# Releasing loads by transposes, moving folds and weight casts, and taking Fourier parts first in a merge

## The chip, the cores and the metric

The kernel runs on the 8 cores of one Trainium2 chip. Each core takes two of the 16 sequences, so no core waits for another one. The metric is the device time in microseconds of the slowest core.

## The reference

One encoder layer, with D = 1024, 2048 tokens, 24 attention heads of 64 in three groups (windows 128, 512 and 2048 with dilations 1, 4 and 16), and a Fourier branch of 4 groups of 128 channels:

```python
proj = einsum('bsd,de->bse', x, w_in)            # q, k, v, u_f and two gates
gate_a, gate_f = sigmoid(...), sigmoid(...)
outs, lses = dilated window attention for the three groups, with a bias by relative position
attn = sum(softmax(lses over groups) * outs)      # 512 channels
y_attn = attn @ w_attn_out
y_four = real(fft2(u_f, axes=(1, 3))) @ w_fourier_out
mix = (gate_a * y_attn + gate_f * y_four) @ w_out
h = layer_norm(ALPHA * x + mix)
out = layer_norm(ALPHA * h + square(relu(h @ w_up + b_up)) @ w_down + b_down)
```

Inputs and output are float32. The matmuls take bfloat16.

## The kernel before

Each of the five engines has an instruction stream written out by hand; semaphores order them. A core goes through its two sequences one after the other, each in five stages.

**Load.** SyncE loads x in 16 tiles of 128 tokens into three buffers (`xs`); a buffer is loaded again when the transposes of its tile are done (`xtr`). TensorE transposes a tile into two PSUM banks (line 303), ScalarE copies one half into `xT` and VectorE the other, and TensorE projects V for the tile before (line 318). In the first sequence the Fourier input weights are multiplied out behind tile 6 (`fourier_weight`). Then come the projections q and k of the first head pair (line 330). GpSimd queues the weights, which are cast to bfloat16 by the transfer: `wv`, `wqk`, the table of biases `tab`, the second `wv`, the second `wqk`, and in the first sequence `wft`. Ahead of x, SyncE loads six constants and writes two vectors to `row_s`, with 4 bytes at a time.

**Attention.** 12 groups k (4 head pairs times 3 dilations, `PAIRS`) of 8 or 4 steps. In a step TensorE makes scores (line 387) for the next step, some dense tiles (projections for later groups, at the end the Fourier input `ab`, line 363), and then the product with V (line 411); ScalarE takes exponentials, VectorE multiplies by the table (line 875) and adds the results into `acc` (lines 822, 823). After a head pair's third group SyncE sends the denominators through DRAM (`den_s`, `rd`, `rden_s`, `rbc`), and VectorE multiplies `acc` by the reciprocals (`product`, line 855). GpSimd loads `wqk` two groups ahead and between them casts weights of the later stages from float32 to bfloat16 in DRAM (`cast_weight`, 17 of them, in the first sequence alone). In the last group VectorE folds x with its mirror image into `xeo` (`fold`, lines 904 and 908), which the `ab` tiles need.

**Fourier.** TensorE transforms over tokens in two halves, VectorE builds `reft` from sums and differences (lines 921, 922), takes the last reciprocals, and makes the last eight products. ScalarE waits for the last of these (line 697) before it copies the Nyquist column; SyncE then moves `nyq` into two rows of `reft`.

**Merge.** For 8 blocks of 128 channels and 4 blocks of 512 tokens: two gates (8 matmuls each, line 476), then attention part and Fourier part (4 matmuls each, line 487); ScalarE takes the sigmoid, VectorE multiplies and adds. GpSimd loads `wg` a block ahead and casts more weights.

**MLP.** Four blocks of 512 tokens: output projection and first norm, 32 tiles up (line 522), then down in two halves (line 527), second norm and store. SyncE loads `wup` two chunks ahead and `wdn` into five buffers, in the order in which it is written there: a wait in that stream holds all that follows.

Of the kernel before, what the change touches and what calls it, by code (L numbers as in the profile page):

```python
# [14 lines left out]
D = 1024  # L15
# [41 lines left out]
NROW = 8  # L57

# [70 lines left out]
def emit(table):  # L129
# [23 lines left out]
    b2b_d = din("b2b", [128, D])  # L153
    out_d = nc.dram_tensor("out", [NSEQ, S, D], F32, kind="ExternalOutput").ap()
# [34 lines left out]
    wft = at("wft", 50624, BF16, [4, D])  # L189
    wv = at("wv", 67008, BF16, [2, 8, 512])  # L190
# [22 lines left out]
    gts = at("gts", 126656, BF16, [2, 2, 512])  # L213
    t12 = at("t12", 130752, F32, [2, 2, 512])
# [29 lines left out]
    g1a_in, c1_in, row_out = ev("g1a_in"), ev("c1_in"), ev("row_out")  # L244
# [26 lines left out]
    MSL = ((0, 128), (128, 256), (256, 260))  # L271

# [8 lines left out]
    def tensor_program(pe):  # L281
# [54 lines left out]
        def fourier_weight():  # L336
            pe.wait_ge(wft_in.sem, wft_in.at(0))
            pe.wait_ge(cst_in[2].sem, cst_in[2].at(0))
            for dc in range(8):
                for gp in range(2):  # L340
                    key = (dc, gp)
                    bk = take(("wfc",) + key, (a_wfc, key))
                    for j in range(2):
                        ins = pe.matmul(bk[:, j * 129:(j + 1) * 129], wft[:, gp * 2 + j, dc * 128:(dc + 1) * 128],
                                        ccsc[:, 0:129], start=j == 0, stop=True, skip_group_check=True)
                    ins.then_inc(wfc_mm.sem, wfc_mm.tick(key))
# [118 lines left out]
        def merge(s):  # L465
            pe.wait_ge(wao_in.sem, wao_in.at(s))
            pe.wait_ge(wfo_in.sem, wfo_in.at(s))
            pe.wait_ge(d_attn.sem, d_attn.at((s, 3, 7)))
            for dc in range(8):
                pe.wait_ge(wg_in[dc % 2].sem, wg_in[dc % 2].at((s, dc)))  # L470
                for tq in range(4):
                    for af in range(2):
                        key = (s, dc, tq, af)
                        bk = take(("gate",) + key, (a_gate, key))
                        for kc in range(8):
                            ins = pe.matmul(bk[:, :], wg[:, 2 * (dc % 2) + af, kc, :], xT[:, kc, cs512(tq)],  # L476
                                            start=kc == 0, stop=kc == 7)
                        ins.then_inc(gate_mm.sem, gate_mm.tick(key))
# [921 lines left out]
```

## Time and profile before

| | us |
|---|---|
| median of 3 runs | 2398.59 |
| lowest, highest of them | 2388.94, 2399.35 |
| the profiled execution, its time | 2386.85 |
| its span on the slowest core (core 7) | 2385.3 |
| spans of the eight cores | 2355.6 to 2385.3 |
| TensorE busy on that core | 2145.2 |
| VectorE, ScalarE, GpSimd busy | 1069.2, 737.2, 320.8 |

All rows below are of core 7 and count time from the start of its span. A row of the order of time gives start, duration, engine, line, operation, and in brackets the idle time before it with what ended that. A row of waits gives who waited for what, in total, how often, and the longest. A row of issues gives the tensor, the issuing queue, the size and the median time from issue to landing.

### The profile page before, as it was taken

The numbers are of one execution on the slowest core, as the hardware profiler recorded it, in microseconds if no ns is written. First come the engines' busy times: TensorE is split into PE (matmuls) and PEld (weight loads), VectorE is DVE, ScalarE is ACT, GpSimd is POOL, SyncE is SP. The second block draws the span as 40 slices with busy tenths as digits, with TensorE's granted clock in tenths as the row PEclk, the third lists the DMA queues.
The fourth block names the chain that finished last, engine by engine and source line by source line (L and its number), as shares of the span: only waits on it lengthen the run. The fifth ranks groups of instructions, "written<-read, shape, count | busy, mean of one in ns | idle before, by whom it ended". The sixth has DMA issues, their size and how long they took to land.

```text
span 2385.3 us, 33114 instructions; the slowest of 8 cores (2355.6 to 2385.3 us)
## 1 busy us (share of the span) xinstructions
PE 2145.2 (90%) x11282; PEld 1053.1 (44%) x11282; DVE 1069.2 (45%) x1841; ACT 737.2 (31%) x1306; POOL 320.8 (13%) x266
## 2 busy tenths in 40 slices
PE   0799899879979999999958999988998899999997
PEld 0545445434434444444424555553444444444443
DVE  0223566544344545454232237774344455454533
ACT  0354555312222132222203445542222322222220
POOL 0000000000030503223020000000000332230402
PEclk9999999989989999999978999999999999999999
DMA  9544571554645162633437102225113425435152
GB/s 131 140 56 51 77 96 36 130 119 80 89 140 213 60 258 71 221 133 132 151 108 179 18 10 46 46 82 142 28 27 124 178 88 206 147 124 201 65 201 82
DMA packets 55876, 267.48 MB, mean 112 GB/s; under 512 B 10322, under 2 KB 10450, under 8 KB 35804
## 3 DMA queue, kind: packets, MB, share of 16 engines
q1 hardware_dynamic: 42116, 209.26, 25.0%
q0 software_dynamic: 13600, 56.10, 16.3%
q8 instruction: 98, 1.61, 0.3%
q14 instruction: 62, 0.51, 0.1%
HBM read 304.36 MB, written 35.92 MB: 143 GB/s over the span
## 4 chain that ended last, share of the span: by engine, by line
PE 79%; DMA 8%; DVE 5%; another core or an unknown queue 3%; issue 2%; POOL 1%; ACT 1%; SPq 0%; DVEq 0%; POOLq 0%; ACTq 0%
PE bank L527 17%; PE bank L522 15%; PE bank L330 13%; PE bank L476 9%; PE bank L318 7%; PE bank L487 5%; PE bank L497 4%; DMA wup<-wup_s 3%; PE bank L411 2%; PE bank L387 2%; DMA rbc<-rden_s 2%; PE bank L303 1%; DVE st L946 1%; PE bank L508 1%
## 5 line engine op out<-in xcount | busy, mean ns | idle before, releaser
L522 PE MATMUL bank<-h1T,wup 128*128 128x512 bf16 x2048 | 459.4, 387 | 27.3 <-DMA wup<-wup_s 23.4
L527 PE MATMUL bank<-wdn,hidT 128*128 128x512 bf16 x2048 | 447.2, 379 | 0.0
L330 PE MATMUL bank<-xT,wqk 128*128 128x512 bf16 x1536 | 359.6, 382 | 0.0
L522 PEld LDWEIGHTS bank<-h1T,wup 128*128 128x128 bf16 x2048 | 202.6, 99 | 283.0 <-issue 53.8
L1018 DVE TENSOR_SCALAR rr<-bank,pvec 128x512 f32<-128x512 f32 x256 | 191.0, 750 | 267.8 <-PE bank L522 266.3
L527 PEld LDWEIGHTS bank<-wdn,hidT 128*128 128x128 bf16 x2048 | 200.4, 98 | 236.2
L748 ACT ACTIVATE hidT<-rr 128x512 bf16<-128x512 f32 x256 | 161.3, 630 | 308.0 <-DVE rr L1018 307.6
L476 PE MATMUL bank<-xT,wg 128*128 128x512 bf16 x1024 | 234.4, 382 | 23.2 <-DVE attnT L855 23.2
L330 PEld LDWEIGHTS bank<-xT,wqk 128*128 128x128 bf16 x1536 | 141.9, 98 | 175.5 <-issue 19.5
L823 DVE TENSOR_TENSOR acc<-bank,acc 65x512 f32<-65x512 f32 (+2 forms) x154 | 128.8, 871 | 141.2 <-PE bank L411 140.7
L318 PE MATMUL bank<-wv,xT 128*128 128x512 bf16 x768 | 180.7, 386 | 6.5 <-DMA wv<-wv 6.2
L675 ACT ACTIVATE PT<-bank 128x448 bf16<-128x448 f32 (+1 forms) x320 | 165.0, 569 | 44.7 <-PE bank L387 35.6
L937 DVE TENSOR_TENSOR t<-bank,gts 128x512 f32<-128x512 f32 x128 | 88.3, 691 | 199.6 <-PE bank L487 196.7
L476 PEld LDWEIGHTS bank<-xT,wg 128*128 128x128 bf16 x1024 | 100.8, 99 | 145.9 <-issue 27.2
L713 ACT ACTIVATE gts<-bank 128x512 bf16<-128x512 f32 x128 | 76.2, 597 | 247.2 <-PE bank L476 241.4
L1081 POOL TENSOR_TENSOR st<-st,mhalf 128x1 f32<-128x1 f32 x64 | 35.1, 548 | 867.0 <-DVE st L952 867.0
L875 DVE TENSOR_TENSOR PT<-PT,tab 128x448 bf16<-128x448 bf16 (+1 forms) x320 | 125.6, 408 | 28.8 <-ACT PT L675 23.9
L303 PE MATMUL bank<-identf,xs 128*128 128x128 f32 x256 | 38.0, 299 | 99.7 <-DMA xs<-x 99.6
L318 PEld LDWEIGHTS bank<-wv,xT 128*128 128x128 bf16 x768 | 89.1, 120 | 77.6 <-issue 16.3
L497 PE MATMUL bank<-wout,mergedT 128*128 128x512 bf16 x512 | 119.2, 388 | 4.0 <-DVE mergedT L940 4.0
L718 ACT ACTIVATE row<-row,st 128x1024 f32<-128x1024 f32 x32 | 39.8, 1243 | 254.4 <-DVE st L955 254.4
L735 ACT ACTIVATE row<-row,st 128x512 f32<-128x512 f32 x32 | 26.1, 815 | 277.8 <-DVE st L955 277.8
(93 smaller groups left out, 1867.1 us busy)
## 6 DMA issues: line engine op xcount, KB each, us to landing
wup<-wup_s SPq DMA_DIRECT2D x64, 1024.0 KB, 5.9
wdn<-wdn_s SPq DMA_DIRECT2D x64, 1024.0 KB, 7.6
xs<-x SPq DMA_DIRECT2D x32, 512.0 KB, 5.0
row<-x SPq DMA_DIRECT2D x32, 512.0 KB, 7.1
out<-row SPq DMA_DIRECT2D x32, 512.0 KB, 2.7
wqk<-wqk POOLq DMA_DIRECT2D x24, 512.0 KB, 6.4
wup_s<-wup POOLq DMA_DIRECT2D x8, 1024.0 KB, 16.1
rbc<-rden_s SPq DMA_DIRECT2D x32, 256.0 KB, 4.8
```

The lines of the kernel that those rows point to most:

```text
L318: ins = pe.matmul(bk[:, :], xT[:, dc, t0:t0 + 127 * d + 1:d], wv[:, g % 2, dc, :], start=dc == 0, stop=dc == 7)
L330: ins = pe.matmul(bk[:, :], wqk[:, k % 2, which, dc, :], xT[:, dc, cs512(tq)], start=dc == 0, stop=dc == 7)
L476: ins = pe.matmul(bk[:, :], wg[:, 2 * (dc % 2) + af, kc, :], xT[:, kc, cs512(tq)], start=kc == 0, stop=kc == 7)
L487: ins = pe.matmul(bk[:, :], w[:, j, dc * 128:(dc + 1) * 128], y[:, j, cs512(tq)], start=j == 0, stop=j == 3)
L497: ins = pe.matmul(bk[:, :], mergedT[:, dc, tok], wout[:, dc, half * 512:(half + 1) * 512], start=dc == 0, stop=dc == 7)
L522: ins = pe.matmul(bk[:, :], wup[:, n % 2, dc, j * 128:(j + 1) * 128], h1T[:, dc, :], start=dc == 0, stop=dc == 7)
L527: return pe.matmul(bk[:, :], hidT[:, fc, sub * 128:(sub + 1) * 128], wdn[(8 * tq + 4 * half + fc // 8) % 5][:, fc % 8, :], start=fc == 0, ...
L675: act.activation(out=PT[:, n % 2, e2, c0:c1], in_=bank[place[("score",) + key]][:, c0:c1], func=AF.Exp).then_inc(a_exp.sem, a_exp.tick(key))
L748: act.activation(out=hidT[:, fc, :], in_=rr[:, fc % 2, :], func=AF.Square).then_inc(a_sq.sem, a_sq.tick(key))
L823: return dve.tensor_tensor(out=av, in0=sv, in1=av, op=ALU.add)
L875: dve.tensor_tensor(out=p, in0=p, in1=t, op=ALU.mult).then_inc(d_mul.sem, d_mul.tick(key))
L1018: dve.tensor_scalar(out=rr[:, fc % 2, :], in0=bank[place[("up",) + key]][:, :], scalar1=pvec[:, BUP + fc:BUP + fc + 1], scalar2=0.0, op0=A ...
```

## The change

The edits, by stage:

- Load: TensorE projects V three tiles behind the transposes (`XLEAD`), and the Fourier weight is made in eight portions behind tiles 8 to 15. GpSimd issues `wft` after the transposes of tile 2, `wqk`, `tab` and the second `wqk` after those of tile 6, and the second `wv` after the last. SyncE has four constants ahead of x; `row1` (three vectors as 8 rows of 3 x 128) is loaded after tile 3, and `row_s` is written from it after all of x, followed by `g2b` and `b2b`. VectorE waits for `row1` at its beginning.
- Attention: folds 0 to 2 run in the steps of group 10, the others in the first five steps of group 11. Casts: one at k = 1, two at k = 2 and 3, one each at k = 6 and 9 behind a wait for a product of the pair before.
- Fourier and merge: `wfo`, three quarters of `wao` and the first `wg` are issued after the table product of the last step of group 10, the last quarter of `wao` after that of group 11, and the next `wg` and ten casts after the last reciprocals have landed. The first channel block takes four Fourier parts and then four attention parts; `gts` and `t12` have four buffers instead of two.
- MLP: `wdn` chunks are issued every second turn, and the next block's first one ahead of the stores.

```diff
+    def merge_order():
+        for dc in range(8):
+            if dc == 0:
+                for af in (1, 0):
+                    for tq in range(4):
+                        yield dc, tq, af
+            else:
+                for tq in range(4):
+                    for af in range(2):
+                        yield dc, tq, af
...
         def merge(s):
-            pe.wait_ge(wao_in.sem, wao_in.at(s))
-            pe.wait_ge(wfo_in.sem, wfo_in.at(s))
-            pe.wait_ge(d_attn.sem, d_attn.at((s, 3, 7)))
...
+            for dc, tq, af in merge_order():
+                key = (s, dc, tq, af)
+                if tq == 0:
+                    pe.wait_ge(wg_in[dc % 2].sem, wg_in[dc % 2].at((s, dc)))
+                bk = take(("gate",) + key, (a_gate, key))
...
+                if key == (s, 0, 0, 1):
+                    pe.wait_ge(wfo_in.sem, wfo_in.at(s))
+                    pe.wait_ge(d_reft.sem, d_reft.at((s, 1, 1)))
+                    pe.wait_ge(a_four.sem, a_four.at((s, "n")))
+                    pe.wait_ge(nyq_in.sem, nyq_in.at(s))
+                if key == (s, 0, 0, 0):
+                    pe.wait_ge(wao_in.sem, wao_in.at((s, 1)))
+                    pe.wait_ge(d_attn.sem, d_attn.at((s, 3, 7)))
...
-            for tt in range(16):
-                x_tile(s, tt)
-                if tt >= 1:
-                    for _ in v_tile(s, 0, tt - 1):
+            for tt in range(16 + XLEAD):
+                if tt < 16:
+                    x_tile(s, tt)
+                if tt >= XLEAD:
+                    for _ in v_tile(s, 0, tt - XLEAD):
                         pass
-                if s == 0 and tt == 6:
-                    fourier_weight()
+                if s == 0 and 8 <= tt < 16:
+                    fourier_weight(tt - 8)
...
-                if k == 11:
-                    if i == 0:
-                        fold(s, 0)
-                    if i < 7:
-                        fold(s, i + 1)
+                if k == 10 and i > 0:
+                    fold(s, i - 1)
+                if k == 11 and i < 5:
+                    fold(s, i + 3)
...
             load_wv(s, 0)
+            pool.wait_ge(xtr.sem, xtr.at((s, 2, 1)))
+            if s == 0:
+                pool.dma_start(out=wft, in_=wft_d).then_inc(wft_in.sem, wft_in.tick(0, 16))
+            pool.wait_ge(xtr.sem, xtr.at((s, 6, 1)))
             load_wqk(s, 0)
             pool.dma_start(out=tab, in_=tab_d).then_inc(tab_in.sem, tab_in.tick(s, 16))
+            load_wqk(s, 1)
+            pool.wait_ge(xtr.sem, xtr.at((s, 15, 1)))
             load_wv(s, 1)
-            load_wqk(s, 1)
-            if s == 0:
-                pool.dma_start(out=wft, in_=wft_d).then_inc(wft_in.sem, wft_in.tick(0, 16))
-                pool.wait_ge(cst_in[5].sem, cst_in[5].at(0))
             for k in range(12):
-                if 1 <= k < 9:
+                for _ in range((0, 1, 2, 2)[k] if k < 4 else 1 if k in (6, 9) else 0):
+                    if k in (6, 9):
+                        pool.wait_ge(d_attn.sem, d_attn.at((s, k // 3 - 2, 5)))
                     cast_weight()
...
-            pool.wait_ge(pv.sem, pv.at((s,) + LAST_PV))
-            pool.dma_start(out=wao, in_=wao_d).then_inc(wao_in.sem, wao_in.tick(s, 16))
+            pool.wait_ge(d_mul.sem, d_mul.at((s, 10, 3, 1)))
             pool.dma_start(out=wfo, in_=wfo_d).then_inc(wfo_in.sem, wfo_in.tick(s, 16))
+            pool.dma_start(out=wao[:, 0:3], in_=wao_d[:, 0:3]).then_inc(wao_in.sem, wao_in.tick((s, 0), 16))
             load_wg(s, 0)
+            pool.wait_ge(d_mul.sem, d_mul.at((s, 11, 7, 1)))
+            pool.dma_start(out=wao[:, 3:4], in_=wao_d[:, 3:4]).then_inc(wao_in.sem, wao_in.tick((s, 1), 16))
+            pool.wait_ge(rden_in[3].sem, rden_in[3].at((s, 3, 3)))
             for dc in range(8):
                 if dc < 7:
                     load_wg(s, dc + 1)
                 cast_weight()
+            cast_weight()
             cast_weight()
...
-                    if fg < 5:
-                        load_wdn(s, 8 * tq + fg)
+                    if fg % 2 == 1:
+                        load_wdn(s, 8 * tq + fg // 2 + 1)
+                    elif tq == 0 and fg == 0:
+                        load_wdn(s, 0)
                     if n + 2 < 32:
                         load_wup(s, n + 2)
                 for c in range(5, 8):
                     load_wdn(s, 8 * tq + c)
+                if tq < 3:
+                    load_wdn(s, 8 * tq + 8)
...
-        sp.wait_ge(d_set.sem, d_set.at("c1"))
-        for n in range(2):
-            sp.dma_start(out=row_s[:, n * D:(n + 1) * D].rearrange("o (c p) -> p (o c)", p=128),
-                         in_=pvec[:, AG1 + 8 * n:AG1 + 8 * n + 8],
-                         allow_slow_non_contiguous=True).then_inc(row_out.sem, row_out.tick(n, 16))
         for s in range(NSEQ):
             sequence_begins(sp, s)
             for tt in range(16):
                 load_x(s, tt)
+                if s == 0 and tt == 3:
+                    sp.dma_start(out=row1, in_=row1_d).then_inc(row1_in.sem, row1_in.tick(0, 16))
+            if s == 0:
+                sp.wait_ge(d_set.sem, d_set.at("c1"))
+                for n in range(2):
+                    sp.dma_start(out=row_s[:, n * D:(n + 1) * D].rearrange("o (c p) -> (o c) p", p=128),
+                                 in_=row1[:, n, :]).then_inc(row_out.sem, row_out.tick(n, 16))
+                for o, d in ((g2b, g2b_d), (b2b, b2b_d)):
+                    sp.dma_start(out=o, in_=d).then_inc(cst_in[5].sem, cst_in[5].tick(0, 16))
```

## Rows read from the trace of the kernel before

**Rows 1.** Issues from 14 to 16 us: queue, size, median time to landing.

```profile
xs<-x SPq DMA_DIRECT2D x1, 512.0 KB, 54.8
row_s<-pvec SPq DMA_DIRECT2D x2, 4.0 KB, 50.7
```

**Rows 2.** Stretches: length, busy time of each engine, granted clock, DMA share, GB/s.

```profile
70.85:136.87 66.02, 64.11 (x369) 38.18 (x370) 19.38 (x28) 32.25 (x80) 1.74 (x3) 1.00 0.51 132
136.87:455.47 318.60, 294.68 (x1977) 163.49 (x1978) 173.57 (x321) 159.32 (x295) 10.55 (x17) 0.97 0.46 70
1237.56:1321.15 83.59, 66.15 (x336) 37.77 (x336) 19.38 (x28) 25.60 (x31) 1.26 (x2) 0.85 0.73 171
1321.15:1622.86 301.71, 289.13 (x1978) 161.93 (x1978) 173.12 (x321) 159.83 (x296) 6.53 (x10) 0.99 0.19 43
```

**Rows 3.** Issues from 0 to 2.5 us.

```profile
wv<-wv POOLq DMA_DIRECT2D x1, 1024.0 KB, 11.8
...
pvec<-pvec SPq DMA_DIRECT2D x1, 36.0 KB, 11.6
```

**Rows 4.** Issues from 1228 to 1236 us, at the beginning of the second sequence.

```profile
tab<-tab POOLq DMA_DIRECT2D x1, 2304.0 KB, 34.2
```

**Rows 5.** Issues from 1250 to 1254 us.

```profile
xs<-x SPq DMA_DIRECT2D x1, 512.0 KB, 17.5
```

**Rows 6.** Issues from 1285 to 1310 us.

```profile
xs<-x SPq DMA_DIRECT2D x4, 512.0 KB, 4.4
wv<-wv POOLq DMA_DIRECT2D x1, 1024.0 KB, 8.0
```

**Rows 7.** TensorE in order of time, 1268 to 1274 us.

```profile
1270.63 1.94 PE L303 MATMUL bank<-identf,xs 128*128 128x128 f32 x8 [11.02 <-DMA xs<-x]
```

**Rows 8.** Issues from 268 to 270 us, in the first sequence's attention.

```profile
wup_s<-wup POOLq DMA_DIRECT2D x1, 1024.0 KB, 17.7
...
rbc<-rden_s SPq DMA_DIRECT2D x2, 256.0 KB, 18.0
```

**Rows 9.** Waits of TensorE, 136.87 to 455.47 us: total, times, longest.

```profile
PE bank L411 <- DVE acc L823: 12.0, 3, 6.3
PE bank L363 <- DVE xeo L908: 8.2, 5, 4.9
```

**Rows 10.** All engines in order of time, 1649 to 1662 us, second sequence.

```profile
1649.80 5.00 DVE L855 TENSOR_TENSOR attnT<-acc,rbc 64x512 bf16<-64x512 f32 x8
1654.90 0.16 ACT L699 ACTIVATE nyq<-bank 4x1 bf16<-4x1 f32 x1 [11.22 <-DVE attnT L855]
...
1655.16 5.12 PE L476 MATMUL bank<-xT,wg 128*128 128x512 bf16 x16 [8.09 <-DVE attnT L855]
1655.36 1.08 SPq L1268 DMA_DIRECT2D reft<-nyq  x2
```

**Rows 11.** All engines in order of time, 482 to 500 us, first sequence.

```profile
489.40 5.03 DVE L855 TENSOR_TENSOR attnT<-acc,rbc 64x512 bf16<-64x512 f32 x8 [6.90 <-DMA rbc<-rden_s]
...
494.79 5.05 PE L476 MATMUL bank<-xT,wg 128*128 128x512 bf16 x16 [15.10 <-DVE attnT L855]
```

**Rows 12.** Waits of TensorE, 700 to 2385 us.

```profile
PE bank L522 <- DMA wup<-wup_s: 23.4, 8, 4.8
```

**Rows 13.** VectorE by line and shape, 1590 to 1623 us: count, busy, mean ns, idle before.

```profile
L904 DVE TENSOR_TENSOR xeo<-xT 128x1024 bf16<-128x1024 bf16 x7 | 4.9, 696 | 0.1
```

**Rows 14.** SyncE's queue in order of time, 805 to 862 us.

```profile
840.41 0.38 SPq L1180 DMA_DIRECT2D wdn<-wdn_s  x1
840.88 0.73 SPq L1170 DMA_DIRECT2D wup<-wup_s  x1
```

**Rows 15.** Issues from 840.35 to 841 us.

```profile
wdn<-wdn_s SPq DMA_DIRECT2D x1, 1024.0 KB, 7.5
wup<-wup_s SPq DMA_DIRECT2D x1, 1024.0 KB, 9.5
```

**Rows 16.** GpSimd in order of time, 610 to 665 us.

```profile
620.24 1.51 POOL L1057 DMA_DIRECT2D wdn_s<-wdn  x3
```

**Rows 17.** Issues from 620 to 621.5 us.

```profile
wdn_s<-wdn POOLq DMA_DIRECT2D x3, 1024.0 KB, 25.5
```

**Rows 18.** SyncE's queue in order of time, 650 to 672 us.

```profile
663.94 3.10 SPq L1158 DMA_DIRECT2D row<-x  x4
```

More of the change, by code:

```diff
@@ L189, in emit @@
     wft = at("wft", 50624, BF16, [4, D])
+    row1 = at("row1", 58816, F32, [3, 128], parts=8)
     wv = at("wv", 67008, BF16, [2, 8, 512])
@@ L212, in emit @@
     wg = at("wg", 118464, BF16, [4, 8, 128])
-    gts = at("gts", 126656, BF16, [2, 2, 512])
-    t12 = at("t12", 130752, F32, [2, 2, 512])
+    gts = at("gts", 126656, BF16, [4, 2, 512])
+    t12 = at("t12", 134848, F32, [4, 2, 512])
     mergedT = at("mergedT", 180064, BF16, [8, S])
@@ L334, in proj_tile, with fourier_weight @@
                 yield
[L336 to L346, printed above, removed]
+        def fourier_weight(dc):
+            if dc == 0:
+                pe.wait_ge(wft_in.sem, wft_in.at(0))
+                pe.wait_ge(cst_in[2].sem, cst_in[2].at(0))
+            for gp in range(2):
+                key = (dc, gp)
+                bk = take(("wfc",) + key, (a_wfc, key))
+                for j in range(2):
+                    ins = pe.matmul(bk[:, j * 129:(j + 1) * 129], wft[:, gp * 2 + j, dc * 128:(dc + 1) * 128],
+                                    ccsc[:, 0:129], start=j == 0, stop=True, skip_group_check=True)
+                ins.then_inc(wfc_mm.sem, wfc_mm.tick(key))
         def a1024_tile(s, b):
@@ new lines, in load_stage @@
+            for tt in range(16 + XLEAD):
+                if tt < 16:
+                    key = (s, tt, 0)
+                    act.wait_ge(xtr.sem, xtr.at(key))
+                    copy(xT[:, 0:4, tt * 128:(tt + 1) * 128],
+                         bank[place[("x",) + key]][:, :].rearrange("p (j t) -> p j t", j=4), a_x, key)
+                if tt >= XLEAD and on_act((tt - XLEAD,)):
+                    v_out(s, 0, tt - XLEAD)
+                if s == 0 and 8 <= tt < 16:
+                    fourier_weight(tt - 8)
@@ L1097, in o_out @@
             z = row[:, tt % NROW, 512:1024]
+            if s == 0 and tt == 0:
+                pool.wait_ge(cst_in[5].sem, cst_in[5].at(0))
             pool.wait_ge(a_o.sem, a_o.at((s, tt)))
@@ L1370, in host_inputs @@
     pvec_parts = [pp(g1), pp(b1), None, None, pp(np.asarray(b_down, f32)[0]), pp(np.asarray(b_up, f32)[0])]
-    shared = dict(wqk=wqk, wv=wv, wft=wft, alt=alt, wg=wg, wao=wao, wfo=wfo, wout=wout, wup=wup, wdn=wdn, tab=tab, dft=dft,
+    row1 = np.ascontiguousarray(np.stack([v.reshape(8, 128) for v in (g1, b1, np.asarray(b_down, f32)[0])], axis=1))
+    shared = dict(row1=row1, wqk=wqk, wv=wv, wft=wft, alt=alt, wg=wg, wao=wao, wfo=wfo, wout=wout, wup=wup, wdn=wdn, tab=tab, dft=dft,
                   ccsc=ccsc, c1024=c1024, identf=identf,
```

143 lines of the change are left out of this document (60 added, 83 removed).

## The prediction

> **What bounds the kernel now.** I read the DMA issues of the start, the busy time by stretch, TensorE's waits in the stretches that fell behind, and then the order of time around the longest ones. TensorE is busy nearly all the time once a stage runs, so what this change can win lies where it stands. Five kinds show.
>
> First, the start. The first tile of x took 54.8 us to land, and the two writes of row_s ahead of it in SyncE's queue 50.7 us [rows 1], so that the first transposes wait until 70.85 us [rows 2]. Wv and pvec, issued within the first 2.5 us, took 11.8 and 11.6 us, that is until 14 us [rows 3].
>
> Second, the load stage itself. From the first transposes to the first scores it took 66.0 us in the first sequence, with TensorE busy for 64.1 of them, and 83.6 us in the second, where GpSimd's loads run beside x [rows 2]. There the table load took 34.2 us [rows 4], a tile of x beside it 17.5 us against 4.4 us later [rows 5, 6], and TensorE stood 11.0 us for such a tile [rows 7].
>
> Third, attention. From scores to the Fourier stage the first sequence takes 318.6 us, the second 301.7 us at a higher granted clock, 0.99 against 0.97 [rows 2]. Only the first one casts weights. There a cast took 17.7 us and the broadcast reciprocals issued behind it 18.0 us [rows 8], and TensorE stands 12.0 us for accumulators that VectorE has not emptied, as VectorE waits for those reciprocals; another 8.2 us go to folds that come late [rows 9].
>
> Fourth, the end of the Fourier stage. The merge starts only when VectorE has done its last eight products [rows 10, 11].
>
> Fifth, the MLP: eight waits for wup, 23.4 us together, at most 4.8 us each [rows 12].
>
> **The parts, costed.** (a) Start. row_s moves behind all of x and is written in rows of 128 from eight partitions, so x stands only behind four small constants, of which pvec lands at 14 us [rows 3]. I put the first tile at 15.5 us. From there I take the second sequence's 83.6 us, less 4 (part b), plus 5 for wft, which now comes while tiles flow (wv, of its size, took 11.8 us; part of it passes behind transposes), plus 4 for the Fourier weight's matmuls, which only this sequence has: scores at 104 us instead of 136.87. That is −33. VectorE now waits for row1 before its first eviction, and SyncE issues row1 only behind tile 3; TensorE's projections of V queue behind that eviction. I give back 3 for it: **−30**. Ends: transfers out of the way altogether, 15.5 + 66.0 = 81.5 us, −55; all of wft's 11.8 us and one more 17.5 us tile on the path, 128 us, −8.
>
> (b) The second sequence's load stage. Wv alone goes first, so tiles 0 to 3 are transposed while V's first projection waits; but the table is still loaded beside x, from tile 6 on, and one tile will again need its 17.5 us. Behind GpSimd's three new waits stand wqk, the table and the second wv; they are wanted only after the last tile. Of 83.6 − 66.0 = 17.6 us I take **−4**; ends −17 and +5.
>
> (c) Casts. The first sequence can win at most 318.6 − 301.7 = 16.9 us. The five casts of the first three groups are over before the first reciprocals, and the other two wait for the products that use them. What can hurt: two casts together ahead of a wqk load in GpSimd's queue. A group is 301.7 / 12 = 25 us on average; wqk 5 is issued about one group after the casts began and is first used about one group later, so 2 x 17.7 = 35 us of casts leave some 10 us for the load itself. That is tight but enough. GpSimd's two new waits for products hold back, in its order, only the cast and the next wqk load, which waits for a later projection anyway. **−15**, ends −17 and 0.
>
> (d) Folds. Each is two instructions of 0.70 us [rows 13]. Three go into the group before, whose VectorE steps have little room. That pushes accumulator evictions by 2 to 3 us, while the 8.2 us of waits, the longest 4.9 us for the first fold [rows 9], go. I take −6.5 a sequence, **−13**; ends −17 and +3, the latter if VectorE, already late, holds TensorE for all three folds' 4.2 us.
>
> (e) Into the merge. In the first sequence VectorE waited 6.9 us for reciprocals [rows 11], as wao, wfo, two wg and a cast were issued with them; they now come earlier or later, and the products follow the Fourier sums at 482.5 us: −6.9. In the second VectorE waits for nothing there: sums until 1649.8, products until 1654.8 [rows 10], so that stays. Taking Fourier parts first does not get under these products. ScalarE's wait for the last product (line 697) is unchanged and stands before the copy that nyq's transfer and the first Fourier part need: ScalarE idles 11.22 us on it, then nyq is issued until 1656.4 [rows 10]. Its landing has no row: above 0, below a tile's 4.4 us [rows 6], so 1656.4 to 1660.8; I take 1658. Before, two gates filled that time, until 1655.16 + 5.12 = 1660.3. Now one gate runs ahead of the products, TensorE stands until 1658, and the other gate, 2.6 us in that row, still comes: about +1 in each sequence. The cast that now follows the reciprocals may hold up nyq in the first: +1.5. Together **−3**; ends −8 and +8.
>
> (f) MLP. wdn's first chunk moves ahead of the stores and the others to every second turn. Before, wdn is issued at 840.41 and wup at 840.88 [rows 14], landing after 7.5 and 9.5 us [rows 15]: 847.9 and 850.4. Without that wdn wup lands about when wdn did, 2.5 us sooner. Six of the eight waits have this shape (one after each of the first three blocks of tokens, in both sequences): −15, and −1 for later, lighter turns: **−16**; ends −5 and −23.
>
> (g) Casts of the merge. The cast that fell into the Fourier stage goes into the merge. Four instead of three then come together after the last wg load, issued from 620.24 on; the middle one of the three took 25.5 us [rows 16, 17], so two take 26 us and four up to 52, until 672. SyncE's first row load came at 663.94 [rows 18]. I take 11 us each, until 664: **+1**; ends 0 and +15. The next wg load and the casts now wait for the last reciprocals, a channel block (some 20 us) before that wg is used.
>
> Not on the path: ScalarE no longer waiting for pvec, g2b and b2b behind x (first used in the MLP), the second wv (issued after the last transpose, used some 25 us later, 8.0 us long [rows 6]), more gts and t12 buffers.
>
> Sum: −30 −4 −15 −13 −3 −16 +1 = −80 us. The profiled execution took 2386.85 us: 2306.9. The three runs lie at 2388.94 to 2399.35 with a median of 2398.59, so that one was the fastest of four; the middle of the four is 2393.8, 6.9 above it. Forecast: 2314 us. A measurement of this kernel tells some 0.5%, 12 us, from no change.
>
> **Rivals.** *Tiles at TensorE's pace* (chance 0.13): with wft, tables and weights released by transposes, no tile waits. For it: in the first sequence the stage ran in 66.0 us with the transfers of weights behind it [rows 2]. Against it: the table still comes in the middle. Parts a and b reach −55 and −17: 2276 us.
>
> *Loads come late* (0.13). The table took 34.2 us from issue to landing [rows 4]; issued behind tile 6, at some 40 us in the first sequence, it would land near 74 there, by slower transfers near 85, when ScalarE wants it; then scores wait, and parts a and b shrink to −8 and +5: 2345 us. The Trainium skill, page "DMA: Bandwidth & Descriptors", section "Rules for kernel authors", speaks for this rival: it advises to issue a DMA early and to wait for it late, and the change holds loads back. The trace disagrees in part: the loads issued early made x wait.
>
> *Casts still stand in attention's way* (0.10), as a wqk load behind two casts: part c becomes 0, 2329 us.
>
> *Fourier parts hide the products' wait* (0.07): TensorE would fill 8.1 us in each sequence, against ScalarE's wait in rows 10: 2314 − 16 = 2298 us.
>
> *Slower* (0.02): the four casts at the end of the merge. The row loads of the first MLP block stand beside them, as the reciprocals did [rows 8], and the MLP starts no sooner than they land. To eat the 80 us they must end 80 us after the first row load, at 744: (744 − 620) / 4 = 31 us per cast. Rows 8 show 17.7, rows 17 about 13. Beyond 31 us each it would be over 2394 us.
>
> **Chances.** The forecast has 0.55; it spans 2290 to 2335 by itself. From 2278 to 2352 also three rivals fall, leaving out the first one and both tails, about 0.2. Faster by over 0.5%: 0.95; within: 0.03; slower: 0.02.
>
> **What would show it.** First transposes at 15 to 18 us and first scores near 104; one or two tiles of x taking over 10 us beside the table; attention within 3 us in both sequences, with no accumulator waits of 5 us; the fold wait of 4.9 us gone; the merge's first Fourier matmul only after ScalarE's copy behind the last product; wup waits of at most 2.5 us; the first row load of the first MLP still about 6 us. If the start yields under 15 us or TensorE waits for wqk, this forecast is wrong.

## The result and the profile after

The changed kernel takes 2315.28 us (median; 2310.35 at best) where the kernel before, on the same chip, takes 2395.91: a ratio of 0.9664, 95% interval 0.9649 to 0.968. The forecast was 2314. The profiled execution took 2314.19 us, against 2386.85. (Ratios here and below are to the kernel before on the same chip; now and then an execution of either kernel is disturbed, and the ratios leave those out.)

By stage, from the first matmul of one to the first of the next. For each stage the length is taken on every core, and the table gives the median of the eight; the last columns are the slowest core's (7 before, 3 after), which the prediction's sum was made on.

| stage (us) | median before | after | slowest before | after | predicted |
|---|---|---|---|---|---|
| start to scores, 1st sequence | 136.9 | 105.3 | 136.9 | 107.0 | −30 |
| load stage, 2nd | 82.9 | 84.3 | 83.6 | 85.1 | −4 |
| attention, 1st | 307.5 | 297.4 | 318.6 | 297.4 | −15 −6.5 |
| attention, 2nd | 301.8 | 296.5 | 301.7 | 297.8 | −6.5 |
| Fourier and merge, 1st / 2nd | 208.0 / 201.7 | 207.6 / 203.3 | 208.6 / 201.8 | 210.6 / 202.5 | −4.4 / +1 |
| from there to the next sequence / the end | 567.0 / 564.4 | 554.3 / 553.7 | 573.5 / 560.6 | 558.9 / 553.3 | −16 +1 |

Stretches of the slowest core after (length, then busy time with instructions of TensorE, its weight loads, VectorE, ScalarE, GpSimd; granted clock, DMA share, GB/s); the first four answer to [rows 2], the last two are the MLPs, from the first matmul up to the last one down:

```profile
15.54:107.04 91.50, 69.72 (x368) 40.69 (x369) 19.86 (x31) 32.60 (x80) 4.81 (x8) 0.87 0.78 164
107.04:404.46 297.42, 290.32 (x1976) 162.16 (x1977) 173.02 (x321) 159.22 (x295) 11.44 (x19) 0.99 0.51 78
1173.96:1259.02 85.06, 65.41 (x336) 38.81 (x338) 19.38 (x28) 25.62 (x31) 3.79 (x6) 0.85 0.70 168
1259.02:1556.81 297.79, 287.97 (x1978) 160.76 (x1977) 172.84 (x321) 159.54 (x296) 8.01 (x12) 1.00 0.23 50
650.18:1158.72 508.54, 500.31 (x2336) 230.28 (x2336) 236.39 (x396) 124.70 (x203) 123.72 (x86) 0.99 0.41 149
1794.12:2298.57 504.45, 498.07 (x2336) 229.92 (x2336) 236.41 (x396) 124.69 (x203) 123.75 (x86) 0.99 0.41 151
```

The start is as drawn: first transposes at 15.54 us instead of 70.85. The stage now runs with 21.8 us of idle TensorE in it, most of it for one tile of x beside the table. This answers to [rows 4, 5, 7]: issues at 40.7 and 42.1 us with KB and us to landing, then TensorE at that tile.

```profile
tab<-tab POOLq DMA_DIRECT2D x1, 2304.0 KB, 25.0
...
xs<-x SPq DMA_DIRECT2D x1, 512.0 KB, 22.0
```

```profile
64.39 1.94 PE L319 MATMUL bank<-identf,xs 128*128 128x128 f32 x8 [14.94 <-DMA xs<-x]
```

Waits of TensorE after (total us, times, longest), answering to [rows 9, 12]: accumulators in the first attention and in the second, then wup over both MLPs. The fold wait is gone; the accumulators' is shorter, but there is now one in the second sequence too (0.5 us in all before).

```profile
PE bank L427 <- DVE acc L836: 3.5, 3, 2.2
...
PE bank L427 <- DVE acc L836: 6.3, 8, 2.7
...
PE bank L537 <- DMA wup<-wup_s: 5.8, 4, 2.6
```

Into the merge, first sequence, all engines in order of time (answers to [rows 11]), and TensorE's row of the second (to [rows 10]):

```profile
431.41 5.00 DVE L868 TENSOR_TENSOR attnT<-acc,rbc 64x512 bf16<-64x512 f32 x8
431.82 0.51 POOL L1070 DMA_DIRECT2D wup_s<-wup  x1
436.51 0.16 ACT L716 ACTIVATE nyq<-bank 4x1 bf16<-4x1 f32 x1 [11.22 <-DVE attnT L868]
...
436.97 5.78 SPq L1298 DMA_DIRECT2D reft<-nyq  x2
...
446.77 1.44 PE L502 MATMUL bank<-reft,wfo 128*128 128x512 bf16 x3 [16.25 <-DMA reft<-nyq]
...
1591.89 1.44 PE L502 MATMUL bank<-reft,wfo 128*128 128x512 bf16 x3 [9.03 <-DMA reft<-nyq]
```

As foreseen, ScalarE's copy waits for the last product, and nyq for that copy. Not foreseen: 16.25 us in the first sequence.

### The profile page after: what moved, and what is told of

It reads as the page before. It is cut to its first block, busy times and chain, and to the rows that moved or that the text cites. A ratio compares the mean times of both kernels' runs of the same rounds, so it can differ in the third digit from the quotient of the medians.

```text
span 2312.6 us, 33203 instructions; the slowest of 8 cores (2289.8 to 2312.6 us)
## 1 busy us (share of the span) xinstructions
PE 2138.8 (92%) x11282; PEld 1053.4 (46%) x11282; DVE 1068.1 (46%) x1841; ACT 737.2 (32%) x1306; POOL 321.0 (14%) x268
## 3 DMA queue, kind: packets, MB, share of 16 engines
q0 software_dynamic: 13888, 56.10, 16.9%
## 4 chain that ended last, share of the span: by engine, by line
PE 84%; DMA 7%; DVE 5%; issue 2%; ACT 1%; POOL 1%; SPq 0%; DVEq 0%; POOLq 0%; ACTq 0%
PE bank L542 17%; PE bank L537 17%; PE bank L346 15%; PE bank L488 9%; PE bank L334 7%; PE bank L502 5%; PE bank L512 4%; DMA xs<-x 4%; PE bank L427 3%; PE bank L403 2%; PE bank L319 1%; DMA wup<-wup_s 1%; DMA rbc<-rden_s 1%; PE bank L523 1%; DVE st L957 1%
## 5 line engine op out<-in xcount | busy, mean ns | idle before, releaser
L537 PE MATMUL bank<-h1T,wup 128*128 128x512 bf16 x2048 | 452.4, 383 | 12.3 <-DMA wup<-wup_s 5.8
L488 PE MATMUL bank<-xT,wg 128*128 128x512 bf16 x1024 | 243.8, 381 | 0.0
L946 DVE TENSOR_TENSOR t<-bank,gts 128x512 f32<-128x512 f32 x128 | 88.5, 692 | 208.6 <-PE bank L502 204.6
L888 DVE TENSOR_TENSOR PT<-PT,tab 128x448 bf16<-128x448 bf16 (+1 forms) x320 | 125.0, 407 | 26.9 <-ACT PT L692 22.1
L334 PEld LDWEIGHTS bank<-wv,xT 128*128 128x128 bf16 x768 | 90.0, 121 | 76.3 <-issue 15.7
L427 PEld LDWEIGHTS bank<-PT,V 128*65 128x65 bf16 x1024 | 85.6, 111 | 44.0 <-issue 12.2
```

The source lines that it names most:

```text
L334: ins = pe.matmul(bk[:, :], xT[:, dc, t0:t0 + 127 * d + 1:d], wv[:, g % 2, dc, :], start=dc == 0, stop=dc == 7)
L427: ins = pe.matmul(obank[k, t][0:65, 256 * e2 + col:256 * e2 + col + n], V[:, g, c, 2 * pp + e2, :], PT[:, par, e2, bcol + pos - q0:bcol + ...
L537: ins = pe.matmul(bk[:, :], wup[:, n % 2, dc, j * 128:(j + 1) * 128], h1T[:, dc, :], start=dc == 0, stop=dc == 7)
L888: dve.tensor_tensor(out=p, in0=p, in1=t, op=ALU.mult).then_inc(d_mul.sem, d_mul.tick(key))
```

## The experiments

Each is the kernel after with one edit, unless it says otherwise. The ratios of e2, e4 and e6 to e9 have intervals that overlap that of the kernel after (0.9649 to 0.968): for these the stages tell the difference, not the total. The median of a stage that an experiment leaves alone differs between runs by some 2 us, by 3.4 in the first merge (181.9 to 185.3) and by 5 to 7 in an MLP.

**Table in nine pieces** (e1)

```diff
-            pool.dma_start(out=tab, in_=tab_d)...
+            for c in range(9):
+                pool.dma_start(out=tab[:, c * 1024:(c + 1) * 1024], in_=tab_d[:, c * 1024:(c + 1) * 1024])...
```

> The table of the load stage goes in nine transfers of 1024 columns instead of one of 9216; nothing else differs from the kernel after. There the table is in flight from 40.7 to 65.7 us in the first sequence, a tile of x issued beside it took 22 us, and TensorE stands 14.9 us for that tile; in the second sequence 13.4 us in the same way. Theory: a tile is late because its packets wait behind the table's long rows one by one, so with rows of a ninth a tile passes nearly as fast as alone. Then both stalls fall below 3 us, scores start near 93 to 96 us instead of 107.0, the second load stage takes 72 to 76 us instead of 85.1, and the time falls by 18 to 26 us. Rival: the two transfers share a bandwidth by bytes, and a tile beside the table is slow whatever the size of its rows. Then stalls and time stay within 3 us, or the table lands later and scores with it.

Ratio 0.9557 (0.9502 to 0.9612); 2297.73 us in the profiled execution. Both load stages (stretches), then an issue of a tile beside the pieces:

```profile
14.81:95.66 80.85, 68.67 (x368) 39.98 (x369) 19.86 (x31) 33.03 (x80) 9.04 (x16) 0.94 0.87 187
1160.79:1236.00 75.21, 65.22 (x338) 37.97 (x340) 19.37 (x28) 25.83 (x31) 8.01 (x14) 0.89 0.84 189
```

```profile
xs<-x SPq DMA_DIRECT2D x1, 512.0 KB, 9.7
```

The tile lands in 9.7 us instead of 22.0, its stall is 2.7 instead of 14.9. Medians of the stages fall from 90.0 to 78.2 and from 84.3 to 74.3: the theory holds, and the rival (bytes alone) is out, since the same bytes move. The DMA queues say how. GpSimd's (q0) and SyncE's (q1), first in the kernel after from 50 to 62 us, while tiles share the engines with the table, then here from 44 to 51 us (packets, MB, time of the packets as a share of 16 engines):

```profile
q0 software_dynamic: 98, 1.81, 89.3%
q1 hardware_dynamic: 98, 0.36, 9.7%
...
q0 software_dynamic: 349, 0.65, 71.7%
q1 hardware_dynamic: 202, 0.76, 33.6%
```

In the kernel after both queues got through 98 packets in these 12 us, as if they took turns; by the shares one of GpSimd's took 1.75 us and one of the tiles' 0.19 us. With rows of a ninth one of GpSimd's takes 0.23 us, and the tiles pass. Between the profiled executions the time fell by 16 us of these 22; 5 us came back in the second MLP and its end (519.4 to 524.4), which no run explains.

**All loads up front** (e2): the three `pool.wait_ge(xtr.sem, ...)` removed.

> GpSimd's three waits for transposes are taken out, so wv, wft, wqk, the table and the second wv are issued at once, beside the first tiles of x; row_s stays behind x. Theory: the loads that are issued early take their turns with x, and tiles 1 to 8 each come late: scores near 120 us instead of 107.0, the second load stage near 91 us instead of 85.1, the time 15 to 25 us longer. Rival: holding back gains nothing, since what is held back is loaded beside later tiles anyway; the kernel before had its second stage's loads at once and took 83.6 us for it. Then the second stage is 82 to 85 us, scores stay near 107 to 110 us, and the time is within 5 us. The Trainium skill, page "DMA: Bandwidth & Descriptors", section "Rules for kernel authors", advises to issue early and wait late, and stands on the side of the rival.

Ratio 0.969 (0.9653 to 0.9726). TensorE's first transposes (at 15.54 us after), and those of the third and fourth tile:

```profile
23.37 1.94 PE L319 MATMUL bank<-identf,xs 128*128 128x128 f32 x8 [23.37 <-DMA xs<-x]
...
34.61 1.94 PE L319 MATMUL bank<-identf,xs 128*128 128x128 f32 x8 [6.69 <-DMA xs<-x]
45.27 1.94 PE L319 MATMUL bank<-identf,xs 128*128 128x128 f32 x8 [8.72 <-DMA xs<-x]
```

Start to scores 109.4 us (median; 105.3 after), second load stage 89.4 (84.3). Holding back is worth 4 and 5 us: the theory's direction, and its size in the second sequence, but a third of it in the first, where what is held back is still loaded beside later tiles. Over all runs that leave them alone the two medians lie at 103.9 to 106.0 and 82.6 to 84.6 us.

**row_s alone** (e3): the kernel before, with the two writes of row_s moved behind the first sequence's x.

```diff
-        sp.wait_ge(d_set.sem, d_set.at("c1"))
-        for n in range(2):
-            sp.dma_start(out=row_s[...], in_=pvec[...], allow_slow_non_contiguous=True)...
         for s in range(NSEQ):
             for tt in range(16):
                 load_x(s, tt)
+            if s == 0:   # the wait and the two writes, unchanged
```

> The kernel before, with only the two writes of row_s moved behind the x tiles of the first sequence (still in their old, element by element form); all loads of GpSimd stay up front. Theory: the start's gain has two parts, and most of it is row_s: scores at 113 to 122 us instead of 136.9, and the holding back of wft, table and second wv brings the rest to 107.0. Rival: row_s and the loads cost the same queue time wherever they are, and x is slow beside the loads: scores stay above 130 us, and the gain came from holding back. A second rival: row_s was all of it, and scores come at 107 to 110 us.

Ratio 0.9858 (0.9803 to 0.9913). First transposes at 38.0 us, scores at 120.6 (medians): 16.3 us of the start's 31.6 are row_s, the theory's share. The transposes come 32 us sooner, but the load stage behind them grows from 66.1 to 82.7 us, with the weights now landing beside x. By e2 some 4 of the rest are the held-back loads; the other 11 go to what else moved from ahead of x (g2b and b2b among them), not tried one by one. Its first attention, with the old casts, took 302.1 us; to this the next run bears.

**Casts as before** (e4): one cast in each of groups 1 to 8.

> The seven casts of the first sequence's attention go back to one for each of groups 1 to 8 (eight casts, so the casts that follow shift by one); the rest is the kernel after. Theory: the earlier casts took away the wait of reciprocals behind casts, some 17 us of the first sequence's attention: from scores to the Fourier stage it is 311 to 317 us instead of 297.4, the second sequence's stays at 297.8, and the time is 12 to 18 us longer. Rival: attention of the first sequence became faster because of the other edits or a higher clock; then it stays at 297 to 301 us.

Ratio 0.9684 (0.9634 to 0.9733), executions from 2320 to 2339 us. The cores differ: the first attention takes 295.7 to 314.2 us, median 300.2. Core 6, the slowest (a cast, the reciprocals issued behind it, TensorE's wait for accumulators):

```profile
wup_s<-wup POOLq DMA_DIRECT2D x1, 1024.0 KB, 17.7
...
rbc<-rden_s SPq DMA_DIRECT2D x2, 256.0 KB, 17.6
```

```profile
PE bank L427 <- DVE acc L836: 15.8, 6, 5.8
```

Core 2, the fastest in this stage:

```profile
wup_s<-wup POOLq DMA_DIRECT2D x1, 1024.0 KB, 11.3
...
rbc<-rden_s SPq DMA_DIRECT2D x2, 256.0 KB, 11.2
```

```profile
PE bank L427 <- DVE acc L836: 3.0, 6, 0.8
```

On both the reciprocals land with the cast; what differs is how long the cast takes. Up to some 13 us it costs little, at 17 it costs 16 us in all. The kernel before shows the same order over its cores: longest reciprocals of 13.2 us with 303.6 us of attention (core 2), 15.8 with 307.0 (core 4), 18.0 with 318.6 (core 7). In e3 they took 11.3 us on the slowest core, hence its 302.1. So the new places of the casts save 17 us on the slowest core, as the theory had it, and 3 on the median one, which is within the rival's 297 to 301 us. Why a cast takes 11 us on one core and 18 on another stays open.

**Folds as before** (e5)

```diff
-                if k == 10 and i > 0:
-                    fold(s, i - 1)
-                if k == 11 and i < 5:
-                    fold(s, i + 3)
+                if k == 11:
+                    if i == 0:
+                        fold(s, 0)
+                    if i < 7:
+                        fold(s, i + 1)
```

> Only the folds go back to their old place (each behind the chain step that follows its group, the first not ahead of the Fourier stage). Theory: in the kernel after, attention of the second sequence takes 297.8 us against 301.7 before, and that difference is the folds; here it is 301 to 302 us again, with one TensorE wait of about 5 us for the first fold at the Fourier stage's first step and without the 2.2 to 2.7 us waits for accumulators in the last two groups; the time is 6 to 9 us longer. Rival: the folds only moved the wait, and the 3.9 us came from the earlier loads of wfo and wao or the later casts; then attention stays at 297 to 298 us and the time within 3 us.

There is no ratio for this run; the profiled execution took 2327.39 us (after: 2314.19). Attention 305.3 and 304.4 us (medians). TensorE's wait for folds in the first sequence, and VectorE just ahead of a fold in the second:

```profile
PE bank L379 <- DVE xeo L921: 12.0, 5, 8.7
```

```profile
1533.85 0.69 DVE L868 TENSOR_TENSOR attnT<-acc,rbc 64x512 bf16<-64x512 f32 x1 [4.29 <-DMA rbc<-rden_s]
```

The folds are worth 8 us in each sequence, more than the forecast's 6.5. But 304.4 is 2.6 above the kernel before with the same folds: something else of the change costs that. The second row shows a candidate, reciprocals that land late, which the next run tries.

**wfo and wao later** (e9)

```diff
-            pool.wait_ge(d_mul.sem, d_mul.at((s, 10, 3, 1)))
+            pool.wait_ge(d_attn.sem, d_attn.at((s, 2, 7)))
```

> The loads of wfo and of wao's first three quarters wait for the last product of the third pair of heads instead of a product of probabilities in group 10; nothing else differs from the kernel after. The run with the old folds showed that earlier folds are worth 8 us a sequence (305.3 against 297.4 us from scores to the Fourier stage, medians of the cores), yet against the kernel before the second sequence won only 5.3 (301.8 to 296.5). Theory: the missing 3 us went to reciprocals that now land beside wfo and wao (10.5 us instead of 3.4) and hold VectorE, and with it TensorE's wait for accumulators of 2.2 to 2.7 us. Then this kernel's attention takes 294 to 295 us in both sequences, that accumulator wait goes, and the merge is as long as before; the time is 3 to 6 us shorter. Rival: VectorE is full in these groups because of the folds themselves; then attention stays at 296 to 298 us, or the loads come late for the merge and the gap before it grows.

Ratio 0.964 (0.9627 to 0.9653). Reciprocals of the third pair, first in the kernel after (wao issued ahead of them), then here, with TensorE's accumulator wait:

```profile
wao<-wao POOLq DMA_DIRECT2D x1, 768.0 KB, 17.5
rbc<-rden_s SPq DMA_DIRECT2D x1, 256.0 KB, 10.5
```

```profile
rbc<-rden_s SPq DMA_DIRECT2D x2, 256.0 KB, 3.9
```

```profile
PE bank L427 <- DVE acc L836: 2.9, 6, 0.7
```

Reciprocals are on time, the 2 us waits are gone, attention is 295.4 and 295.6 us, on every core within 0.3 of that. This cause is shown, for 2.0 and 0.9 us, at the lower end of the theory's 2 to 3 in one sequence and under it in the other. The merge did not wait for these loads, but its first gap stayed (15.7 us).

**Merge's first block in the old order** (e6)

```diff
-            if dc == 0:
-                for af in (1, 0):
-                    for tq in range(4):
-                        yield dc, tq, af
-            else: ...
+            for tq in range(4):
+                for af in range(2):
+                    yield dc, tq, af
```

> The merge's first channel block goes back to the old order (block of tokens by block of tokens, attention part ahead of Fourier part); the larger gts and t12 buffers and the later wait for wao's last quarter stay. Theory of the prediction: Fourier parts first hide nothing, since nyq is issued only behind ScalarE's copy after the last product; from the Fourier stage to the merge's end the kernel with the old order takes 1 to 3 us less in the second sequence (200 to 202 us, after: 203), and the wait of 9 us before the second part's matmuls becomes 6 to 8 us. Rival: the Fourier parts hide the products' wait; then this kernel is slower by about 8 us in each sequence.

Ratio 0.9633 (0.9613 to 0.9654). TensorE at the first attention and the first Fourier part, first sequence:

```profile
435.10 1.86 PE L497 MATMUL bank<-attnT,wao 128*128 128x512 bf16 x4 [6.15 <-DVE attnT L863]
...
442.63 1.40 PE L497 MATMUL bank<-reft,wfo 128*128 128x512 bf16 x4 [2.51 <-DMA reft<-nyq]
```

Merges of 177.5 and 176.4 us instead of 183.4 and 179.2: the new order alone costs 6 and 3 us. Two gates ahead of the wait and an attention part behind it cover more than one gate does. The rival is out.

**Cast behind nyq** (e7)

```diff
-            pool.wait_ge(rden_in[3].sem, rden_in[3].at((s, 3, 3)))
+            pool.wait_ge(nyq_in.sem, nyq_in.at(s))
```

> GpSimd waits for the landing of nyq, instead of that of the last reciprocals, before it issues the next wg and the cast of wup; nothing else differs from the kernel after. Theory: in the first sequence the cast was in flight (431.8 to 446.3 us) when nyq was issued, nyq landed with it at 446.6, and TensorE stood 16.3 us where the second sequence, which has no casts, shows 9.0. Then the first gap shrinks to 9 to 10 us, the merge of the first sequence takes about 7 us less (near 176 us instead of 183), the second one is unchanged, and the time is 5 to 8 us shorter. Rival: nyq is slow by itself (its issue alone took 5.8 us there), or the cast only moves on to another transfer; then the gap stays above 14 us, or the merge gives back what the gap won.

Ratio 0.9642 (0.961 to 0.9675). The first sequence:

```profile
436.20 1.11 SPq L1298 DMA_DIRECT2D reft<-nyq  x2
...
438.84 1.44 PE L502 MATMUL bank<-reft,wfo 128*128 128x512 bf16 x3 [9.10 <-DMA reft<-nyq]
```

Gap 9.10 as in the second sequence, first merge 179.1 (183.4 after, and 186.4 to 178.9 on the slowest core), second unchanged. The theory holds: the cast costs 4 to 7 us here, and nyq's issue takes 1.1 us instead of 5.8 without it.

**ScalarE not behind the products** (e8): `act.wait_ge(d_attn.sem, d_attn.at((s, 3, 7)))` removed.

> ScalarE's wait for the last product of attention, ahead of its copies of the last Fourier sums, is taken out; TensorE and SyncE still wait for all that they use. Theory: this wait is what keeps the Fourier parts from hiding the products. Without it ScalarE copies right behind the sums, nyq is issued some 5 us sooner, the second sequence's gap before the merge's Fourier matmuls shrinks from 9.0 to 3 to 5 us, and the time is 4 to 10 us shorter (in the first sequence the cast that is in flight may keep nyq where it is). Rival: VectorE works in order, its products stand ahead of the step that the Fourier part needs, and the gap stays at 8 to 9 us in both sequences.

Ratio 0.9652 (0.9631 to 0.9672). First sequence, then TensorE in the second:

```profile
428.35 0.51 POOL L1069 DMA_DIRECT2D wup_s<-wup  x1
428.53 1.15 SPq L1297 DMA_DIRECT2D reft<-nyq  x2
...
443.68 1.86 PE L502 MATMUL bank<-reft,wfo 128*128 128x512 bf16 x4 [16.25 <-DMA reft<-nyq]
...
1587.98 1.87 PE L502 MATMUL bank<-reft,wfo 128*128 128x512 bf16 x4 [6.41 <-DMA reft<-nyq]
```

In the second sequence the gap is 6.41, between theory (3 to 5) and rival (8 to 9). There nyq is issued at 1582.68 us, behind VectorE's last Fourier sum, and takes some 5 us; the next wg, issued at 1581.13 us, lands just before it, at 1587.69. In the kernel after, with wg landed first, nyq took 2.6 us, and so it did in e7. In the first sequence it is issued while the products run and yet lands with the cast, 15 us later.

**Four gates ahead** (e12): in the first block TensorE runs all four Fourier gates, then waits, then the four Fourier parts.

```diff
-                bk = take(("gate",) + key, (a_gate, key))
-                for kc in range(8): ...
+                for t in range(4) if key == (s, 0, 0, 1) else () if dc == 0 and af == 1 else (tq,):
+                    kg = (s, dc, t, af)
+                    bk = take(("gate",) + kg, (a_gate, kg))
+                    for kc in range(8): ...
```

> The kernel after with one edit: TensorE runs the four gates of the first channel block's Fourier parts before the first wait for nyq, instead of one; casts, ScalarE's wait and all else stay. Theory: Fourier parts first failed to hide the products because only one gate stood ahead of them. Three more gates (1.9 us each at full clock) take 5.7 us out of the gap of 9.0 us in the second sequence, leaving 3 to 3.5, and out of the 12 to 16 us of the first, leaving 7 to 10; the merge becomes 5 to 7 us shorter in each, and the time 10 to 14 us. Rival: the time goes to ScalarE's and SyncE's work on the path, which the gates only push back (ScalarE's sigmoids of four gates and its table load run in order), so that nyq's copy or the sigmoids become late and the merge wins under 3 us in each.

Ratio 0.9588 (0.9565 to 0.9612). Second sequence:

```profile
1581.12 5.08 PE L504 MATMUL bank<-reft,wfo 128*128 128x512 bf16 x15 [3.85 <-DMA reft<-nyq]
```

Gaps 9.64 and 3.85, merges 176.9 and 174.0 us: 6.5 and 5.2 less. Fourier parts first do hide the products, once there is work to put ahead of them.

**Old order of MLP loads** (e10): wdn as before, a chunk in each of the first five turns of a block of tokens.

> Only SyncE's order of loads in the MLP goes back to the old one (a wdn chunk in each of the first five turns of a block of tokens). Theory: the 16 to 22 us that the two MLPs won came from wup no longer landing behind wdn and the stores; then TensorE's waits for wup are eight again, near 23 us together with 4 to 5 us for the longest, and each MLP takes 10 to 11 us longer (from its first matmul to the next sequence 532 us instead of 521, median of the cores); the time is 18 to 23 us longer. Rival: the MLP became shorter through a higher granted clock after a better load stage, and the order of loads gave only the 2.5 us of six waits, 15 us in all; then the waits are the same but the time is only 12 to 15 us longer.

Ratio 0.9774 (0.9759 to 0.9788), 26 us more. TensorE's waits for wup over both MLPs; then the 4.8 us behind a wait of 4.69 us, and the next 4.8:

```profile
PE bank L537 <- DMA wup<-wup_s: 25.6, 9, 4.7
```

```profile
801.28:806.08 4.80, 4.80 (x12) 1.72 (x13) 0.75 (x1) 0.20 (x1) 0.00 (x0) 0.51 1.03 425
806.08:810.88 4.80, 4.80 (x24) 2.16 (x22) 1.53 (x3) 1.69 (x3) 0.00 (x0) 1.00 0.31 109
```

Behind the same point after the change, where the wait was 2.55 us:

```profile
798.48:803.28 4.80, 4.80 (x15) 1.89 (x16) 0.75 (x1) 0.63 (x1) 0.00 (x0) 0.64 0.71 299
```

The waits are back, and behind this one TensorE ran 4.8 us at half the clock (0.51; the lower of its levels, 1.2 and 2.4 GHz): 12 matmuls instead of 24, some 2.4 us more. Behind the next two the clock was 0.50 and 0.70. The two MLP stretches, on the same core as in the kernel after:

```profile
649.95:1171.07 521.12, 504.93 (x2336) 231.34 (x2336) 236.45 (x396) 124.66 (x203) 123.81 (x86) 0.98 0.40 146
1807.07:2325.29 518.22, 502.70 (x2336) 230.87 (x2336) 236.46 (x396) 124.66 (x203) 123.76 (x86) 0.98 0.40 147
```

They are 26.4 us longer than after: 17.1 us of idle time, and 9.2 us of busy time for the same matmuls. So the rival, which counts only the waits (12 to 15 us), is out, and the theory (18 to 23) is short by some 3.

**Five edits together** (e11): e1, e7, e8, e9, e12.

> The kernel after with five edits: the table in nine pieces, GpSimd's cast behind nyq, ScalarE's copies of the last Fourier sums not behind the products, wfo and wao behind the last product of the third pair of heads, and all four gates of the first channel block's Fourier parts ahead of those four parts. Theory: the load stages win 12 and 10 us (as they did alone), the first merge 4 to 7, attention 2 to 3 in each sequence; and with three more gates (some 1.9 to 2.6 us each) ahead of the wait for nyq the gap of 6.4 us (9.0 in the kernel after) goes below 1.5 us in both sequences, another 5 to 6 each. In sum 38 to 48 us less: 2268 to 2278 us by the ratio to the kernel before (0.946 to 0.951). Rival: edits that free the same queues at the same time do not add up, above all nyq's transfer meets the loads that now come later; then the gap stays above 4 us and the time falls only by what the pieces of the table give, 20 to 25 us.

Ratio 0.9444 (0.9429 to 0.9458); 2268.27 us in the profiled execution. First sequence:

```profile
415.51 6.85 PE L490 MATMUL bank<-xT,wg 128*128 128x512 bf16 x31 [0.16 <-issue]
...
422.20 3.62 PE L504 MATMUL bank<-reft,wfo 128*128 128x512 bf16 x16
```

No gap is left; both merges take 167.8 us (183.4 and 179.2 after), load stages 79.8 and 74.5, attention 295.4 and 295.6. By medians that is −10.2 −9.8 −15.6 −11.4 −2.0 −0.9 = −50, some 4 come back in and around the MLPs, and the profiled times differ by 46. This version beats both kernels, by 5.6% and, from 0.9444 / 0.9664, by 2.3%.

## Why the prediction was right, and where it was wrong

The total is 1 us off, partly because misses cancel. On the profiled pair the parts come to −72.7 us for −80; by the ratio the kernel gained some 80, and the 6.9 us that the forecast added for a profiled execution quicker than the median cover the difference. On the slowest cores, against the forecast's terms:

(a) Start: −29.8 for −30, in part by luck. The first transposes (15.54 us for 15.5) and the tile beside the table (22.0 us) came as drawn; about half of the gain is row_s (e3). But the term takes in part b's −4, which did not come, and its +12 for the Fourier weight, wft and row1 was too large by as much: the first load stage is 6.4 us longer than the second. Of these, 4.3 us are TensorE's extra busy time (69.72 against 65.41), as priced for the Fourier weight, and 2.2 us its wait for VectorE's first copy behind row1 (3 in the forecast); wft shows no price of its own.

(b) Second load stage: +1.5 for −4, **wrong**. The step that failed: that transposing tiles 0 to 3 while V's projection waits would win time. Against the 82.6 to 84.6 us of the runs that leave this stage alone, the change moved it little or not at all. From the first to the last transposes it did shorten, by 2.1 us (61.2 to 59.1, medians); but V now lags three tiles, so two more V tiles stand behind the last transposes, and from there to the scores it takes 25.1 us instead of 21.7. What the stage really waits for is a tile beside the table's long rows: nine pieces give 10 us (e1).

(c) Casts: the first attention's excess over the second, 16.9 us, is gone as forecast (−15). But it was the excess of the slowest core; on the median core casts cost 3 to 5 us (e4; 10.1 us less in the first attention, 5.3 in the second). Two casts ahead of a wqk load did no harm: no row of wqk stands among TensorE's waits.

(d) Folds: on the slowest cores the second sequence, free of casts, got 3.9 of the 6.5, **mis-sized**. The folds themselves gave 8 (e5). The step that missed is a cost not seen: wfo and wao, issued earlier, ride beside the third pair's reciprocals (10.5 us instead of 3.9), which takes 1 to 2 us of it (e9); the other 2 or so are not accounted for. In the first sequence (c) and (d) together came to −21.2 for −21.5.

(e) Into the merge: +2.7 for −3 over both sequences, **wrong** in the first (+2.0 for −4.4). VectorE's 6.9 us wait for reciprocals went, and the mechanism (ScalarE's wait, nyq behind it, one gate ahead) was right in both. The step that failed is the +1.5 for a cast that may hold up nyq. It holds it until it lands itself: 16.25 us of gap, 7 above the second sequence's (e7). The order's own price was mis-sized too: 6 and 3 us, not 1 (e6). That the second sequence shows +0.7 for +1 is luck: with the old order its stage takes 200.6 us (201.7 before, 203.3 after; medians), so another part of the change, which no run names, wins back 1 us.

(f) MLP: −22.1 for −16 (1035.1 to 1013.0 us for both), **mis-sized**. The two stretches of the kernel before:

```profile
700.04:1220.05 520.01, 503.94 (x2336) 231.24 (x2336) 236.27 (x396) 124.79 (x203) 124.05 (x86) 0.98 0.40 146
1856.37:2371.44 515.07, 501.51 (x2336) 230.51 (x2336) 236.28 (x396) 124.88 (x203) 124.05 (x86) 0.99 0.40 147
```

Length less TensorE's busy time is 29.6 us there and 14.6 after: the waits gave 15.0 us, as the term of −16 had it. The other 7.1 are busy time for the same 2336 matmuls a stretch (1005.4 to 998.4 us): the low clock behind the waits, which the term left out; with the old order of loads they are back (1007.6 us, e10).

(g) Casts at the merge's end: four landed within 42 us, 10.5 each for 11 assumed; the first row load took 5.4 us, and from the merge's end to the MLP it is −0.8 for +1.

None of the rivals happened. Tiles still waited beside the table, attention kept its gain, and the Fourier parts did not hide the products. "Loads come late" failed as the table landed at 65.7 us and ScalarE turned to it at 87.8. The Trainium skill, page "DMA: Bandwidth & Descriptors", section "Rules for kernel authors", advises to issue early; the trace disagrees here, as issuing all at once cost 4 and 5 us in the two load stages (e2).

## What to carry to other kernels

In this kernel small transfers on the critical path landed with, or were slowed by, the large one in flight ahead of them: make the large one wait for the small one (e7, e9), or cut it into shorter rows (tried on the table alone, e1). An order that is to hide a wait needs work ahead of that wait; count the instructions that can really run there. And price a stall of the matmul engine with the slow clock that follows it, on the core that sets the time and on the median one.

## What the runs showed that was not expected

- The same bytes in rows of a ninth let a tile pass in 9.7 us instead of 22.0; a packet of GpSimd's queue took 0.23 us instead of 1.75.
- A DRAM-to-DRAM cast of 1 MB took 9.7 to 15.5 us (medians by core in the execution after), and nyq's and the reciprocals' small transfers, issued right behind it, took as long (15 us in e8, 17.6 in e4).
- Behind a wait of 4.69 us the granted clock was 0.51 over the next 4.8 us (e10); behind one of 2.55 us, with TensorE busy without a break for the 14 us before it, it was 0.64 (after).
